# A projection's opening reordered (x of group 2 loaded into freed weight space, all weights split on VectorE, norm chain placed by count), and stick-breaking units handed on by halves of heads

**Profile.** One profiled execution on the slowest core, in us unless ns is written; L12 is line 12 of the kernel. 1 busy time (PEld: TensorE's weight loads), 2 busy tenths in 40 slices (PEclk: granted clock), 3 DMA queues, 4 the chain that ended last, 5 costly groups with the idle time before them and its releaser, 6 DMA issues. The chain is left out here.

```text
span 894.9 us, 13641 instructions; the slowest of 8 cores (887.1 to 894.9 us)
## 1 busy us (share of the span) xinstructions
PE 847.9 (95%) x5598; PEld 749.8 (84%) x5598; DVE 488.9 (55%) x762; ACT 362.9 (41%) x546; POOL 56.6 (6%) x91
## 2 busy tenths in 40 slices
PE   5889998999999999999999799999998999989798
PEld 4789998899898998988989789898886777767586
DVE  3746655544564455635523362583334987978642
ACT  4444434333352433524311451422234674576430
POOL 1200000000000000000000000300000211000000
PEclk9989999899999999999999999999997999989899
DMA  6432431435142351333312631445664821410242
GB/s 203 131 117 73 130 117 61 127 118 184 65 142 104 118 182 65 130 115 118 119 60 90 214 100 49 156 157 205 222 213 109 257 72 37 93 62 2 69 167 94
DMA packets 68679, 108.43 MB, mean 121 GB/s; under 512 B 10309, under 2 KB 50250, under 8 KB 66698
## 3 DMA queue, kind: packets, MB, share of 16 engines
q1 hardware_dynamic: 68618, 107.57, 37.5%
HBM read 71.57 MB, written 32.57 MB: 116 GB/s over the span
## 5 line engine op out<-in xcount | busy, mean ns | idle before, releaser
L605 PE MATMUL a_tok_ps<-a_wt_hi,a_h_hi 128*128 128x264 f32 (+1 forms) x512 | 160.8, 314 | 3.8 <-POOL a_wt_lo L413 3.1
L607 PE MATMUL a_tok_ps<-a_wt_hi,a_h_lo 128*128 128x264 f32 (+1 forms) x512 | 159.4, 311 | 0.0
L606 PE MATMUL a_tok_ps<-a_wt_lo,a_h_hi 128*128 128x264 f32 (+1 forms) x512 | 159.3, 311 | 0.0
L591 PE MATMUL a_chan_ps<-a_h_hi,a_wc_hi 128*128 128x512 f32 (+1 forms) x400 | 143.9, 360 | 7.2 <-DVE a_h_lo L185 4.0
L593 PE MATMUL a_chan_ps<-a_h_hi,a_wc_lo 128*128 128x512 f32 (+1 forms) x400 | 140.8, 352 | 0.0
L592 PE MATMUL a_chan_ps<-a_h_lo,a_wc_hi 128*128 128x512 f32 (+1 forms) x400 | 140.6, 352 | 0.0
L605 PEld LDWEIGHTS a_tok_ps<-a_wt_hi,a_h_hi 128*128 128x128 f32 x512 | 97.4, 190 | 4.6 <-POOL a_wt_lo L413 3.5
L606 PEld LDWEIGHTS a_tok_ps<-a_wt_lo,a_h_hi 128*128 128x128 f32 x512 | 97.5, 190 | 0.3
L607 PEld LDWEIGHTS a_tok_ps<-a_wt_hi,a_h_lo 128*128 128x128 f32 x512 | 97.3, 190 | 0.0
L591 PEld LDWEIGHTS a_chan_ps<-a_h_hi,a_wc_hi 128*128 128x128 f32 x400 | 77.6, 194 | 17.8 <-DVE a_h_lo L185 4.2
L1890 DVE TENSOR_TENSOR_SCAN s_left<-s_stay,s_carry,s_zero 128x513 f32<-128x513 f32 x64 | 80.5, 1302 | 17.0 <-ACT s_stay L1586 17.0
(11 more groups left out here) (252 smaller groups left out, 1345.4 us busy)
## 6 DMA issues: line engine op xcount, KB each, us to landing
a_xt<-in_x_view SPq DMA_DIRECT2D x15, 1024.0 KB, 5.1
b_w_raw<-in_w_own SPq DMA_DIRECT2D x17, 512.0 KB, 5.4
tok<-a_tok SPq DMA_DIRECT2D x16, 388.0 KB, 3.4
km<-a_km_tok SPq DMA_DIRECT2D x16, 384.0 KB, 3.6
b_v<-tok SPq DMA_DIRECT2D x7, 776.0 KB, 6.8
b_km<-km SPq DMA_DIRECT2D x7, 768.0 KB, 5.4
i_keys<-ks SPq DMA_DIRECT2D x20, 256.0 KB, 4.0
ks<-a_ks_hi SPq DMA_DIRECT2D x16, 256.0 KB, 2.5
```

Of the source, the lines that this page charges most:

```text
L591: nc.tensor.matmul(out, wc_hi[:, i, k, :], hi, start=(k == 0), stop=False)
L605: nc.tensor.matmul(out, hi[:, k, t], wt_hi[half][:, k, :], start=(k == 0), stop=False)
L606: nc.tensor.matmul(out, hi[:, k, t], wt_lo[half][:, k, :], start=False, stop=False)
L607: mm = nc.tensor.matmul(out, lo[:, k, t], wt_hi[half][:, k, :], start=False, stop=(k == KC - 1))
```

**Starting point.**

| | before |
|---|---|
| time, median of 3 runs | 904.24 us (901.69 to 907.25) |
| the profiled execution: its own time | 896.72 us |
| its span on the slowest core (core 5) | 894.9 us |
| spans of all cores | 887.1 to 894.9 us |
| mean granted TensorE clock, by core | 0.971 to 0.982 |
| busy: TensorE / VectorE / ScalarE / GpSimd | 95% / 55% / 41% / 6% |

**Computes.**

```python
h = _rmsnorm(x, norm_g)                      # x: 4096 x 1024
proj = h @ w_in
(qa, ka, va, za, qm, km, vm, im, fm, om, zm, qs, ks, vs, zs) = jnp.split(proj, idx, axis=-1)
...
def _stick_breaking(q, k, v):                # 4 heads of 64
    def block(args):                         # 128 queries against all keys
        z = jnp.einsum('bhqd,bhkd->bhqk', q_blk, kf) * scale
        u = jnp.where(before, jax.nn.log_sigmoid(-z), 0.0)
        rem = lax.cumsum(u, axis=3, reverse=True) - u
        a = jnp.where(before, jnp.exp(jax.nn.log_sigmoid(z) + rem), 0.0)
        return jnp.einsum('bhqk,bhkd->bhqd', a, vf)
...
y = jnp.concatenate([y_a, y_b, y_c], axis=-1)
return x + y @ w_out
```

**Change tried.** Five things change in the first stage, and one in the stick-breaking stage.

- x of group 2 is loaded into the part of h_own where the raw weight pieces 3 and 4 had lain, once those are split; the other groups stay in xt, and the own tokens of group 3 are stored to h_own only after group 2 is split and all weights are done.
- The low parts of the last two weight pieces, before on GpSimd, are computed on VectorE, after the reduction of group 1 and ahead of the convolution of group 0.
- In VectorE's first group the scaling and split of group 1 stand between the convolution blocks; before, they came after all of them.
- The tables have a place after every channel block (C0 to C4) and every token unit (T0 to T3), and the steps for groups 2 to 5 stand earlier.
- The turning of group g's convolved km comes behind the first channel block of group g + 1; before, it ended group g for groups 0 to 3.
- In the stick-breaking stage the sigmoid, the turning and the copy out of PSUM are one instruction (for the turning: one signal) for each head of the unit, and each has its own count; before, one served both heads.

The diff leaves out the hunks in which `self.x[...]` only becomes `self.x(g)`.

```diff
--- before.py
+++ after.py
@@ -77,9 +77,8 @@
 
 
 
-    def __init__(self, nc, sb, ps, sem, x, hi, lo, reuse, squares):
-        self.nc, self.x, self.hi, self.lo, self.reuse = nc, x, hi, lo, reuse
-        self.x_in = [sem(f"x_in{i}") for i in range(len(x))]
+    def __init__(self, nc, sb, ps, sem, x, x_loaded, hi, lo, reuse, squares):
+        self.nc, self.x, self.x_loaded, self.hi, self.lo, self.reuse = nc, x, x_loaded, hi, lo, reuse
         self.squares = squares
         self.inv = sb("inv", [P, GROUP])
         self.total_ps = ps("total_ps", [P, GROUP])
@@ -115,9 +114,9 @@
 
     def square(self, act, g):
 
-        act.wait_ge(self.x_in[0], 16 * g)
+        act.wait_ge(*self.x_loaded(g))
         act.wait_ge(*((self.summed, g - 1) if g > 1 else (self.totalled, 1)))
-        self.nc.scalar.activation(self.squares[:], self.x[0], ACT.Square).then_inc(self.squared, 1)
+        self.nc.scalar.activation(self.squares[:], self.x(g), ACT.Square).then_inc(self.squared, 1)
 
     def reduce(self, dve, g):
 
@@ -218,14 +217,15 @@
         at = slots.index(slot(g)) * GROUP
         return slice(at, at + GROUP)
 
-    OPEN, MID, KM, KS, TOK1, TOK3 = range(6)
-    SQUARE = {(1, OPEN): 2, (1, TOK3): 3, (2, TOK1): 4, (3, KS): 5}
-    REDUCE = {(1, OPEN): 2, (1, TOK3): 3, (2, TOK3): 4, (3, KS): 5}
-    TOTAL = {(1, KM): 2, (2, MID): 3, (2, TOK3): 4, (3, TOK1): 5}
-    ROOT = {(1, KM): 2, (2, MID): 3, (2, TOK3): 4, (3, TOK1): 5}
-    SCALE = {(1, KM): 2, (2, MID): 3, (3, OPEN): 4, (3, TOK3): 5}
-    HIGH = {(1, KS): 2, (2, KM): 3, (3, OPEN): 4, (3, TOK3): 5}
-    LOW = {(1, KS): 2, (2, KM): 3, (3, OPEN): 4, (3, TOK3): 5}
+    OPEN, C0, C1, C2, C3, C4, T0, T1, T2, T3 = range(10)
+    SQUARE = {(0, T2): 2, (1, C3): 3, (2, C1): 4, (2, T3): 5}
+    REDUCE = {(1, OPEN): 2, (1, C2): 3, (2, C1): 4, (3, OPEN): 5}
+    TOTAL = {(1, C1): 2, (1, T0): 3, (2, C3): 4, (3, C1): 5}
+    ROOT = {(1, C1): 2, (1, T0): 3, (2, C3): 4, (3, C1): 5}
+    SCALE = {(1, C1): 2, (1, C4): 3, (2, C2): 4, (3, C1): 5}
+    HIGH = {(1, C2): 2, (1, T1): 3, (2, C4): 4, (3, C2): 5}
+    LOW = {(1, C2): 2, (1, C4): 3, (2, C4): 4, (3, C2): 5}
+    X_APART = 2
     with ExitStack() as ctx:
         sb, ps, sem = allocator(nc, ctx, "a_")
         xt = sb("xt", [P, KC, GROUP])
@@ -247,14 +247,13 @@
         tok = [sb("tok0", [P, GTILES, TOK])]
         shift = [sb("shift0", [P, GTILES, W_VS])]
         ident, cw, cb = sb("ident", [P, P]), sb("cw", [P, KM_BLOCKS, TAPS]), sb("cb", [P, KM_BLOCKS])
-        steps_made = sem("steps_made")
+        steps_made, x_in = sem("steps_made"), sem("x_in")
         ZERO_ROW, HALO_ZERO, ONES_KEPT = 2, 3, 5
         shift_in = [sem(f"shift_in{b}") for b in range(2)]
         chan_ps, tok_ps, turn_ps = ps("chan_ps", [P, 3, 512]), ps("tok_ps", [P, 2, 512]), ps("turn_ps", [P, GTILES, 512])
 
         const_in, w_hi_done, w_ready = sem("const_in"), sem("w_hi_done"), sem("w_ready")
         w_in = [sem(f"w_in{b}") for b in range(RAW)]
-        last_ready = sem("last_ready")
         chan_done, tok_done, km_turned = sem("chan_done"), sem("tok_done"), sem("km_turned")
         km_kept, halo_kept, ks_hi_done, ks_split, tok_kept, km_tok_kept, gates_kept = (sem(n) for n in (
             "km_kept", "halo_kept", "ks_hi_done", "ks_split", "tok_kept", "km_tok_kept", "gates_kept"))
@@ -264,11 +263,17 @@
         def reuse(act, g):
 
             if slot(g) == 0 and g < SLOTS:
-                act.wait_ge(w_ready, CHAN_BLOCKS + 2)
-                act.wait_ge(last_ready, 1)
+                act.wait_ge(w_ready, CHAN_BLOCKS + 3)
             if g >= SLOTS:
                 act.wait_ge(tok_done, (g - SLOTS + 1) * 2 * GTILES)
-        norm = Normaliser(nc, sb, ps, sem, [xt[:]], lambda g: h_hi[:, slot(g)], lambda g: h_lo[:, slot(g)], reuse,
+        x_apart = spare[:, size:size + KC * GROUP].rearrange("p (k t) -> p k t", k=KC)
+
+        def x_place(g):
+            return x_apart if g == X_APART else xt[:]
+
+        def x_loaded(g):
+            return (w_in[3], 32) if g == X_APART else (x_in, 16 * (g - (g > X_APART)))
+        norm = Normaliser(nc, sb, ps, sem, x_place, x_loaded, lambda g: h_hi[:, slot(g)], lambda g: h_lo[:, slot(g)], reuse,
                           space[:, 0:KC * GROUP].rearrange("p (k t) -> p k t", k=KC))
         conv, km_tok = sb("conv", [P, KM_BLOCKS, GROUP]), sb("km_tok", [P, GTILES, W_KM])
         tok.append(sb("tok1", [P, GTILES, TOK]))
@@ -289,8 +294,13 @@
             @block.sync
             def _(sp):
                 def load_x(g):
-                    sp.wait_ge(*((norm.h_ready, g - 1) if g > 1 else (norm.chunk_ready, KC)))
-                    sp.dma_start(xt[:], A["x_view"][g]).then_inc(norm.x_in[0], 16)
+                    if g == X_APART:
+                        sp.wait_ge(w_ready, CHAN_BLOCKS)
+                        sp.dma_start(x_apart, A["x_view"][g]).then_inc(w_in[3], 16)
+                    else:
+                        ahead = g - 2 if g == X_APART + 1 else g - 1
+                        sp.wait_ge(*((norm.h_ready, ahead) if g > 1 else (norm.chunk_ready, KC)))
+                        sp.dma_start(xt[:], A["x_view"][g]).then_inc(x_in, 16)
 
                 def load_weight(i):
                     if i < CHAN_BLOCKS:
@@ -324,6 +334,8 @@
                 for i in range(RAW, W_PIECES):
                     sp.wait_ge(w_ready, i - RAW + 1)
                     load_weight(i)
+                load_x(X_APART)
+                load_x(X_APART + 1)
                 def store_keys(g):
                     at = slice(g * GROUP, (g + 1) * GROUP)
                     sp.wait_ge(ks_split, kept_through(g, KS_BLOCKS - 1, KS_BLOCKS))
@@ -333,6 +345,9 @@
                 def keep_own(g):
 
                     j = g // 4
+                    if j == 0:
+                        sp.wait_ge(norm.h_ready, X_APART)
+                        sp.wait_ge(w_ready, W_PIECES)
                     sp.wait_ge(norm.scaled, (g + 1) * KC)
                     sp.dma_start(h_own[:, :, j * CHUNK:(j + 1) * CHUNK], xt[:, :, GROUP - SLOT:GROUP - P]).then_inc(own_kept, 16)
                     sp.dma_start(h_own[:, :, OWN_HALOS + j * P:OWN_HALOS + (j + 1) * P], xt[:, :, GROUP - P:]).then_inc(own_kept, 16)
@@ -366,8 +381,6 @@
                     sp.dma_start(A["km"][:, g * GTILES:(g + 1) * GTILES, :], km_tok[:]).then_inc(km_out, 16)
                 for n, groups in enumerate(phases):
                     first, last = groups[0], groups[-1]
-                    if n in (2, 3):
-                        next_x(n + 2)
                     if len(groups) == 2 and n < LAST:
                         next_x(last + 2)
                     for g in groups:
@@ -375,10 +388,8 @@
                     if len(groups) == 2:
                         store_steps(first - 2)
                         load_shift(first - 1)
-                    if n in (0, 1):
-                        next_x(n + 2)
-                    if n == 3:
-                        next_x(6)
+                    if n in (1, 2, 3):
+                        next_x(n + 3)
                     if n == LAST - 1:
 
                         sp.wait_ge(norm.summed, GROUPS - 1)
@@ -407,10 +418,6 @@
                 nc.gpsimd.memset(km_raw[0][:, :, 0:HALO], 0.0).then_inc(norm.ones_set, 1)
                 for b in range(2):
                     nc.gpsimd.memset(tok[b][:], 1.0).then_inc(norm.ones_set, 1)
-                for i in range(CHAN_BLOCKS + 2, W_PIECES):
-                    raw, hi, lo = weight(i)
-                    pool.wait_ge(w_hi_done, i + 1)
-                    nc.gpsimd.tensor_tensor(lo, raw, hi.bitcast(F32), ALU.subtract).then_inc(last_ready, 1)
                 def keep_gates(g):
                     pool.wait_ge(tok_kept, (g + 1) * 2 * GTILES)
                     nc.gpsimd.tensor_copy(gate_raw[:, :, g * GTILES:(g + 1) * GTILES],
@@ -495,13 +502,14 @@
                         high_keys(0, b)
                     high_weight(CHAN_BLOCKS + 2)
                     high_weight(CHAN_BLOCKS + 3)
-                    for v in range(2 * GTILES):
-                        keep_tokens(0, v)
-                        if v == 1:
-                            norm.root(act, 1)
-                        if v == 2:
-                            norm.high(act, 1)
-                            finish_conv(0)
+                    keep_tokens(0, 0)
+                    norm.root(act, 1)
+                    keep_tokens(0, 1)
+                    norm.high(act, 1)
+                    keep_tokens(0, 2)
+                    ahead(0, T2)
+                    keep_tokens(0, 3)
+                    finish_conv(0)
 
                 def ahead(n, at):
                     if (n, at) in SQUARE:
@@ -512,22 +520,19 @@
                         norm.high(act, HIGH[n, at])
 
                 def single(g):
-                    ahead(g, OPEN)
                     for m in range(KM_BLOCKS):
                         keep_km(g, m)
-                        if m == 0:
-                            ahead(g, MID)
```

(111 more changed lines are left out.)

**Forecast.** TensorE, busy 95% of the span, was taken to bound the kernel through idle time and reduced clock. 14 us from the opening and 4 from the stick stage made 904.2 - 18 = 886 us, range 878 to 897 us.

**After the run.** Change in run time: -2.4%.

| | before | after |
|---|---|---|
| time, median | 903.07 us (4 runs) | 882.17 us (882.12 to 882.83, 4 runs) |
| ratio, 95% interval | | 0.9755 (0.9723 to 0.9788) |
| the profiled execution: its own time | 896.72 us | 882.13 us |
| its span on the slowest core | 894.9 us (core 5) | 880.4 us (core 2) |

A forecast was written before the change was run, and what follows sets the result against it.

The forecast's parts named there:

- 1.5 us for new waits: Opening: last weight piece about 0.5 us late, about 1 us at the turning of group 0, taken off the gain.
- The sum of the opening: First stage: 5.6 + 4.1 + 3.95 = 13.7, less 1.5, plus some 2 us of clock: 14 us gained.
- the idle time of 5.6 us from 36 to 60 us: Opening: TensorE idle for 24.00 - 18.37 = 5.6 us, counted as gain with all weights on VectorE.
- the 3.95 us at the first pair: First pair: TensorE's 3.95 us wait for the low part of group 5 goes, as groups 3 to 5 are split ahead.
- some 2 us of clock: Behind the wait at the first pair: some 2 us gained from TensorE's reduced clock.
- the first two terms: Opening, 36 to 60 us: 5.6 us of TensorE idle time and 4.1 us of reduced clock, both counted as gain.
- The clock term: Opening, 36 to 60 us: granted clock of 0.83, worth 0.17 x 24 = 4.1 us of gain.
- The stick units: Stick-breaking stage: handing on halves starts the scan about 0.4 us earlier and the turning one scan earlier; 4 us gained.
- The reason given: Stick-breaking stage: most units are held by TensorE itself, so earlier scans and turnings count for only 4 us.
- The window that the prediction had read: Stick stage, 750 to 860 us: TensorE idle for 11 us, with a clock of 0.92, another 9 us.
- The way to the other side: Halves add 15 us on ScalarE, reaching the scores-to-scan chain; opening only moves its waits: 906 us; no separate chance given.

The follow-up runs named there:

- the opening alone: The changed first stage with the stick-breaking stage of before, against the kernel before: 881.06 us, ratio 0.9816, on the chip of the whole change's second run.

**Why the prediction was right, and where its sum was off.**

**The direction and the size held.** The forecast was 886 us, 18 us less than before, in a range of 878 to 897. The kernel took 882.17 us, against 903.07 us for the one before, a ratio of 0.9755 (0.9723 to 0.9788).

**The main cause is the separate place for x of group 2, together with the steps for groups 2 to 5 and the turnings that it lets stand elsewhere.** With the first stage's change alone the kernel took 0.9816 (0.9784 to 0.9848) of the time of the kernel before, 16.5 us of the 898.9 that this took on the same chip. With only the half of it that concerns the first group (all weights on VectorE, group 1's steps earlier) it took 0.9971 (0.9947 to 0.9996), 2.6 us. The rest, 13.9 us, came only when the place, the tables and the later turning were added. The place is needed for them: with the changed orders and x of group 2 through the common buffer, the opening (from the first channel matmul to the first paired one) took 141.3 us in place of 123.2, because on the slowest core ScalarE stood still for the two loads for 8.40 and 10.30 us and TensorE behind it for 7.74 and 9.64. What the place gives with the tables of before, what the place and the tables give with group 1's steps where they were, and what the later turning gives by itself, was not run.

**What went from the opening is TensorE's idle time.** Over the eight cores its median in the opening fell from 12.8 to 1.7 us, 11 of the 14 us by which the opening became shorter. Gone are 3.1 us for the weight parts of GpSimd, 2.7 for the turning of group 0, up to 2.6 for the total of group 2, 1.2 for the total of group 3 and 3.95 at the first pair. New is a wait of 0.4 to 2.2 us for the total of group 4, at about 93 us, whose x was loaded from 80.35 us on in the profile after. The prediction had put 1.5 us for new waits at the last weight piece and at the turning of group 0; the piece cost 0 to 1.3 us and the turning nothing.

**The sum of the opening: the size was near, the attribution was wrong, and two errors met.** The prediction added the idle time of 5.6 us from 36 to 60 us, 4.1 us for a granted clock of 0.83 there, and the 3.95 us at the first pair, took off 1.5 us for new waits, and expected 14 us with some 2 us of clock. Measured were 14 us in the opening and 1 us in the pairs; by time, 16.5. But it took the first two terms for the price of GpSimd's late weights and of the reduction that ran beside it. Removing both causes gave 2 us in the opening (137.1 to 135.0), not 9.7. Of the 5.6 us of idle time only 3.14 were the wait for GpSimd; the other 2.49 were the turning of group 0, which stood right behind the last token unit and waited for ScalarE's silu, and with both causes removed it still waited 2.7 to 2.8 us. Some 1.2 us of the rest came back at the next step that had not moved: the load of x of group 2 still waited for the common buffer, and TensorE for the total made from it. Also, with all else changed and the weights put back on GpSimd, the opening became only 2.1 us longer: TensorE waited for that piece again (1.6 us on seven cores, 2.8 on one), and no later wait grew.

The clock term was too large, since it was read on one core: with the same idle time of 5.6 to 5.8 us from 36 to 60 us, the granted clock there was 0.83 on core 5, 0.87 on core 1, 0.93 on three cores and 1.00 on three, among them core 2:

```profile
36.00:60.00 24.00, 18.17 (x127) 17.61 (x127) 18.64 (x26) 9.86 (x13) 6.15 (x3) 1.00 0.09 26
```

And cores 1 and 5, with the lowest clock, did not wait for the total of group 2 afterwards, for which the six others waited 1.2 to 2.6 us. The sum left out the waits for the totals of groups 2 and 3, which made up for what the clock term had too much. That it met the 14 us is partly luck.

**The 3.95 us at the pair were read rightly.** They were the split of group 5, which stood behind group 3's last token unit in program order. With the steps placed earlier TensorE went through without that wait, and the granted clock from 150 to 165 us was 1.00, against 0.77 before. The paired groups then took 346.4 us on every core in a second run of the whole change, against 347.5: 1.1 us, and 1.9 with the turning of 0.8 us that now stands in them, where the prediction had put some 2 us for the clock behind this gap.

**The clock is a small part of the gain.** In the opening the lower level stood for 6.8 us before and 3.4 after, in the median of the cores, and costs at most half of that. The two levels behind these means are 1.2 and 2.4 GHz. The Trainium skill, "TensorE: Matmul & The Clock Gate", section "Part 1: The HAM clock gate", says that the throttled state is the default and activity releases it; the trace agrees, as far as both stretches that lost their gaps also lost their low clock (0.83 and 0.77 to 1.00 on the slowest cores), but three cores had the gaps of the first stretch and a clock of 1.00 in it.

**The stick units gave what was forecast.** 4 us were expected, without a sum that gives them; the whole change took 4.1 us less than the opening alone on the same chip, and the stage, from its first scores to its last output matmul, shrank from 159.7 to 155.1 us. The reason given was right too: TensorE itself holds most units (busy for 149.4 of 159.1 us on one core), and mainly the waits of the turning for the scans went, from 4.2 to 0.8 us there. Over that core's stage the idle time fell from 9.7 to 6.5 us and the busy time from 149.4 to 148.6, with a granted clock of 0.96 and then 0.97. The window that the prediction had read, 750 to 860 us, reaches past the stage, which ran from 679 to 841 us on the slowest core: 4.46 of its 11 us of idle time are one wait in the output projection behind it, which the change does not touch.

**The way to the other side did not come.** It held that the halves would cost ScalarE 15 us and come into the chain from scores to scan. ScalarE's work in the stage rose from 99.4 to 106.9 us of busy time on the compared core, about half of that: a pair of halves for the sigmoid takes 1.09 us in all and not 1.20. ScalarE had room for it: it was busy for 106.9 of 155.1 us.

**What to carry to other kernels.**

When an engine waits at several places fed by one chain (here load, square, total, scale, split), ask for each wait what causes it before putting their sum down to one cause. Here the late weights accounted for 3.1 of 12.8 us; most of the other waits hung on a buffer or on a place in program order, and removing the first left them and made one longer. Find what paces the chain, here one input buffer whose next load waits for the last split, and give it a second place before moving the steps. Where such an order is changed without the buffer, the engine that runs the chain in order blocks other work: 18 us were lost here in a stage of 123. And read a term such as the granted clock on several cores: the slowest is often the one where it is largest.

**What the runs showed of the hardware.**

A short VectorE instruction that starts beside a GpSimd `tensor_tensor` can last until that one ends: with the last two weight pieces put back on GpSimd, 0.42 us became 2.59, and 0.41 became 2.50, beside GpSimd instructions of 2.46 and 2.60 us. It was so on seven of eight cores; on the eighth both instructions ended before GpSimd began and took 0.42 and 0.41 us. In the kernel before, two reduction steps beside GpSimd took 6.32 us in place of 1.95 and ended 0.6 us after it. I had expected a slowdown spread over the overlapping work, not a stop of one instruction. The Trainium skill, "VectorE: DVE Perf Modes", section "Two Vector instructions with no wait between them", mentions a second SBUF read interface of VectorE that is shared with GpSimd. That fits the stop of the first, an addition of two inputs; for the second, with one tensor input, the trace shows the stop, and which interface it used was not tested.
